# State-space loop of a two-layer trunk: rotated products summed on GpSimd, 24 output products per chunk, another order of the half units

## What was changed

GpSimd adds the two products of the second rotation, the second one with its two halves exchanged, in place, after each chunk's turn, under a semaphore of its own. TensorE then needs 8 direct and 16 output products per chunk in place of 8 and 32. The half unit of the gated projection stands ahead of the output products in TensorE's program.

```diff
+        s5_sum = sem("s5_sum")
...
             def s5_out(c):
-                pe.wait_ge(s5_p, c + 1)
+                pe.wait_ge(s5_sum, c + 1)
                 if c >= 1:
                     pe.wait_ge(s5_ge, c)
...
-                    for k, w, m in ((0, 0, 0), (0, 1, 1), (1, 1, 0), (1, 0, 1)):
+                    for k in range(2):
                         for g in range(2):
                             own = slice(64 * g, 64 * g + 64)
                             n = S_OUT + (2 * t + k) * HD
-                            last = mm(y_bank()[own, t, :], slot_of(c)[own, n:n + HD], pp[own, c % 2, w, t, m, 0:NC4],
-                                      start=False, stop=((k, m) == (1, 1)))
+                            last = mm(y_bank()[own, t, :], slot_of(c)[own, n:n + HD], pp[own, c % 2, 0, t, k, 0:NC4],
+                                      start=False, stop=(k == 1))
...
             for c in range(1, KC):
                 if c + 1 < KC:
                     s5_in(c + 1)
-                s5_out(c - 1)
                 if c >= 8:
                     glu_piece(c - 8)
+                s5_out(c - 1)
...
+            def s5_unturned(c):
+
+                pool.wait_ge(s5_p, c + 1)
+                both = pp[:, c % 2, :, :, :, 1:NC4 + 1]
+                tt(both[:, 0], both[:, 0], both[:, 1, :, ::-1, :], ALU.add).then_inc(s5_sum, 1)
...
             for c in range(KC):
                 s5_turned(c)
+                if c >= 1:
+                    s5_unturned(c - 1)
                 if c + 2 < KC:
                     s5_input(c + 2)
                 if c >= 4:
                     s5_low(c - 4)
+            s5_unturned(KC - 1)
```

## The computation

```python
# layer 1: grouped complex-diagonal state-space model, 128 groups of 16 channels, 64 complex states each
def s5_grouped(u, lam_re, lam_im, log_step, b_re, b_im, c_re, c_im, d_skip):
    lam_bar = jnp.exp(lam * step)
    bu = jnp.einsum('blgh,gph->blgp', uf.astype(jnp.complex64), b_bar)
    _, h = lax.associative_scan(_linear_combine, (a, bu), axis=1)      # a = lam_bar at every frame
    y = jnp.real(jnp.einsum('blgp,ghp->blgh', h, c)) + d_skip * uf
...
y = s5_grouped(h, ...)
g = jax.nn.gelu(y) @ w_glu[j]
val, gate = jnp.split(g, 2, axis=-1)
x = x + val * jax.nn.sigmoid(gate)
```

## Where the time went without the edit

| | before |
|---|---|
| median of 3 runs | 2118.88 us (2114.79 to 2119.39) |
| profiled execution, its own time | 2116.3 us |
| its span | 2114.5 us |
| TensorE busy | 2038.8 us (96%) |
| VectorE busy | 1345.4 us (64%) |
| ScalarE busy | 941.2 us (45%) |
| GpSimd busy | 736.7 us (35%) |
| mean granted TensorE clock | 0.984 |

### Profiler output for the unedited kernel

How to read it: one execution, slowest core, us unless ns; L and a number is a source line. 1 busy time by engine, 2 the same in 40 slices (tenths; PEclk the granted TensorE clock), 3 DMA queues, 4 the chain that set the end, 5 groups by cost and what they waited for, 6 DMA issues and landing times.

```text
span 2114.5 us, 38021 instructions
## 1 busy us (share of the span) xinstructions
PE 2038.8 (96%) x13955; PEld 1760.9 (83%) x13955; DVE 1345.4 (64%) x1515; ACT 941.2 (45%) x1244; POOL 736.7 (35%) x1084
## 2 busy tenths in 40 slices
PE   8989699999999999999996999999999999999998
PEld 7778588888887888888885888888888888888887
DVE  6876667755674567567656766676556656655653
ACT  6345544444443444444452344444444444444443
POOL 2152126988898898881134501000000000000000
PEclk9999899999999999999997999999999999999999
DMA  7534475666665666577785665655665665655653
GB/s 213 168 103 130 114 204 175 197 197 208 193 207 176 211 191 210 190 234 228 249 287 171 210 190 169 199 182 179 194 185 178 194 186 176 193 188 177 191 189 130
DMA packets 374602, 399.99 MB, mean 189 GB/s; under 512 B 23152, under 2 KB 367488, under 8 KB 370400
## 3 DMA queue, kind: packets, MB, share of 16 engines
q1 hardware_dynamic: 366912, 371.77, 56.6%
q0 software_dynamic: 5216, 24.52, 3.6%
q10 hardware_dynamic: 2368, 2.24, 0.3%
HBM read 371.87 MB, written 25.17 MB: 188 GB/s over the span
## 4 chain that ended last, share of the span: by engine, by line
PE 68%; POOL 19%; DVE 5%; issue 4%; ACT 2%; DMA 1%; ACTq 0%; DVEq 0%; POOLq 0%
PE ps L605 41%; PE ps L607 21%; POOL stg L1901 2%; POOL t L1899 2%; POOL t L1900 2%; POOL stg L1902 2%; DVE Wl L1291 1%; POOL t L1897 1%; POOL t L1898 1%; PE px L887 1%; ACT Wh L969 1%; PE px L869 1%; POOL stg L1904 1%; POOL bp L1876 1%; PE ps L906 1%
## 5 line engine op out<-in xcount | busy, mean ns | idle before, releaser
L605 PE MATMUL ps<-A,Wh 128*128 128x512 f32 x5152 | 1815.9, 401 | 21.7 <-DVE A L1615 17.7
L607 PE MATMUL ps<-A,Wl 128*128 128x256 f32 x5152 | 1397.0, 281 | 0.0
L1291 DVE TENSOR_TENSOR Wl<-raw,Wh 128x1024 fp32r<-128x1024 f32 x660 | 838.4, 1282 | 606.2 <-ACT Wh L969 599.9
L605 PEld LDWEIGHTS ps<-A,Wh 128*128 128x128 f32 x5152 | 953.2, 189 | 235.6 <-issue 21.6
L969 ACT ACTIVATE Wh<-raw 128x1024 fp32r<-128x1024 f32 x660 | 689.1, 1057 | 785.4 <-PE ps L607 517.5
L607 PEld LDWEIGHTS ps<-A,Wl 128*128 128x128 f32 x5152 | 976.3, 190 | 29.3
L1791 POOL TENSOR_TENSOR sq<-xT 128x512 f32 (+1 forms) x24 | 31.4, 1309 | 324.8 <-DVE xT L1716 152.7
L1127 ACT ACTIVATE A<-cross 128x512 f32 (+1 forms) x64 | 40.4, 632 | 207.4 <-DVE cross L1631 207.4
L1362 DVE TENSOR_TENSOR cross<-ps,cross 128x512 f32<-128x512 f32 x163 | 111.3, 683 | 9.4 <-ACT cross L973 9.2
L973 ACT ACTIVATE cross<-ps 128x512 f32<-128x512 f32 x165 | 96.0, 582 | 12.7 <-PE ps L605 9.6
L1634 DVE TENSOR_TENSOR A<-cross,A 128x512 f32 (+1 forms) x64 | 46.2, 721 | 57.4 <-ACT A L1127 57.4
(11 more groups left out here) (320 smaller groups left out, 1274.6 us busy)
## 6 DMA issues: line engine op xcount, KB each, us to landing
raw<-in_w_up_dram SPq DMA_DIRECT2D x256, 512.0 KB, 3.9
raw<-in_w_down_dram SPq DMA_DIRECT2D x256, 512.0 KB, 4.3
raw<-in_w_glu_dram SPq DMA_DIRECT2D x64, 512.0 KB, 4.5
raw<-in_w_in_e_dram SPq DMA_DIRECT2D x52, 512.0 KB, 3.9
raw<-in_w_out_e_dram SPq DMA_DIRECT2D x32, 512.0 KB, 4.8
s_params<-stg POOLq DMA_DIRECT2D x16, 1024.0 KB, 6.0
slot<-s_params SPq DMA_DIRECT2D x13, 1024.0 KB, 6.9
slot_last<-s_params SPq DMA_DIRECT2D x3, 1024.0 KB, 7.4
```

What stands on the lines that cost most here:

```text
L605: wide = lambda: mm(ps[:, b + t, :], Wh[:, s, c, cols], A[:, k, :], start=(n == 0), stop=(n == KC - 1))
L607: half = lambda: mm(ps[:, b + t, 0:L], Wl[:, s, c, cols], A[:, k, 0:L], start=False, stop=False)
L1291: tt(Wl[:, s], raw[:, s], Wh[:, s].bitcast(F32), ALU.subtract).then_inc(lo_split, 1)
```

## A guess before measuring

TensorE was taken to bound the loop's second half, with VectorE the next limit, and not its first half. Winning 4 to 5 us and losing 2 to 3 gave 2118.9 - 2 = 2117 us, range 2111 to 2123 in 8 of 10.

## Timing with the edit

New time over old: 1.0062, so slower.

The changed kernel takes 2130.06 us (median of 4 runs, 2127.07 to 2132.15) against 2117.2 us before (4 runs): a ratio of 1.0062, 95% interval 1.0047 to 1.0077. It is slower by some 13 us, and the whole difference lies in the loop.

The account below looks back on a forecast made before the run.

Parts of the forecast that it names:

- 24 products take two fifths off TensorE's 2.43 us of output products: Second half of the loop, TensorE the limit: 24 in place of 40 products remove 0.97 us a chunk, leaving 4.04 us.
- GpSimd's sum would take as long as its difference, 1.27 us: On GpSimd, each chunk: the new sum has the size of its difference and so takes 1.27 us.
- the half unit, standing ahead of the outputs, would cover most of the sum: Second half of the loop: TensorE's half unit, 1.60 us, ahead of the outputs covers most of GpSimd's 1.27 us sum.
- the first half of the loop would lose 2 to 3 us and the second win 4 to 5: Whole loop: 2 to 3 us lost to the sum's delay and TensorE's pauses, 4 to 5 us won later.
- the sum would cost time by delaying the store and the load of the parameters five chunks ahead: First half of the loop: 1.27 us added between VectorE's product and the outputs delays the store and that load.
- VectorE leaves 0.65 us a chunk in the second half: Near the loop's end VectorE is busy 6.07 of 7 us, capping the gain at 0.65 us a chunk, about 5 us.
- The 2 us forecast as won in all: Whole kernel: 4 to 5 us won against 2 to 3 us lost, about 2 us net, 2118.9 to 2117 us.
- The strongest way to the other side: First half: TensorE stays at the lower clock, nothing is won back, 2124 us; slower by over 0.2% had chance 0.23.

## Looking back

### Why the prediction was wrong

The main cause: the new sum on GpSimd closes a ring through the program order of three engines. GpSimd sums; TensorE's output products wait for the sum; ScalarE's gelu waits for the products; behind the gelu in ScalarE's program stands the high part of a chunk three earlier; GpSimd's low part waits for that; and behind the low part in GpSimd's program stands the next difference, then the next sum. (The high part is the rounded copy of a result that was stored and read back, the low part what the rounding left off.) Once round takes 5.6 us, each step starting as the one before ends, against 5.0 us that TensorE needed per chunk before. Swapping two calls in ScalarE's program, so that the high part is made ahead of the gelu, took the kernel from a ratio of 1.0062 to one of 0.9983 to the kernel before, with the sum and everything else of the change in place. Leaving the sum out did nearly the same (0.9991).

Where the loop's time went can be read from the trace of the changed kernel. Its ten passes from chunk 5 to chunk 15 take 60.5 us against 51.2. Ten times the ring's 5.6 us is 56, 4.8 us more than before. In three passes TensorE was at its lower level for a part or the whole (granted clock 0.74, 0.79 and 0.50), and they took 6.35, 5.95 and 6.78 us: 2.3 us more. In two the sum ran beside VectorE's split of weights, and they took 6.8 and 6.6 us: 2.2 us more, some 0.2 us of it again the lower level (clock 0.84 in the first of the two). The rest of the loss is at the two ends of the loop. Before chunk 5 it is 2.1 us, of which 1.1 us lie in one pass that TensorE filled at its lower level (5.36 us at a clock of 0.52; before, 4.26 us at 0.99). After chunk 15 it is 3.8 us, where the last passes of the ring run on and TensorE met its lower level again (0.61 from 1209 to 1216 us, 1.00 before).

Point by point:

- That 24 products take two fifths off TensorE's 2.43 us of output products held: output products took 1.45 us.
- That GpSimd's sum would take as long as its difference, 1.27 us, held for most: the median is 1.19 us. Beside VectorE's split it was 2.2 us, three times in sixteen, which the prediction didn't count.
- That the half unit, standing ahead of the outputs, would cover most of the sum is the step that failed. The sum was booked as a delay of 1.27 us on one path, set against time in which TensorE has other work. Its place in GpSimd's program wasn't followed on: what stands behind it there, and what that waits for. TensorE waited 25.3 us for the sum in 13 pauses, up to 3.3 us each. With the outputs ahead of the half unit again the kernel was just as slow (ratio 1.0079), so the order made no difference.
- That the first half of the loop would lose 2 to 3 us and the second win 4 to 5 had the first term too small and the second one's sign wrong: in the traced executions the loop lost 6.8 us up to the difference of chunk 9, and 8.3 us behind it.
- That the sum would cost time by delaying the store and the load of the parameters five chunks ahead isn't seen. In the kernel before, once its loop had begun, TensorE paused four times ahead of its input products, 4.9 us in all, for something that the profile doesn't name; in the kernel after it had no such pause.
- That VectorE leaves 0.65 us a chunk in the second half, about 5 us in all, was meant as a bound; with the ring cut, by the high part made ahead of the gelu, a pass took 4.8 us against 5.12. The 2 us forecast as won in all are near what the change brings with the ring cut (2112.0 against 2114.9 us) or with the sum left out (2112.1). The prediction valued a loop that the change didn't produce.
- The strongest way to the other side was named as a lower clock, at 2124 us. The clock did fall, from 0.92 to 0.83 over 1118 to 1240 us. But by itself it didn't make the kernel slower: in the kernel with the high part first it was still 0.88, and that kernel was faster than before. By the passes counted above, some 3.6 of the loop's 15.2 us go with it, and a part of the 3.8 us after chunk 15 that isn't separated.

What stays open: whether the high part ahead of the gelu would help the kernel before as well wasn't tried, so how much of the 2.9 us gained by that run belongs to the swap and how much to the smaller products isn't separated. Why TensorE's clock fell in the passes where it did wasn't tested by a run of its own.

### What to carry to other kernels

When work moves to an engine with idle time, don't ask only whether the time suffices; go through that engine's program behind the new instruction and ask of each wait whether its release comes, through any engine's program order, from the new instruction of the same pass. If it does, a ring is closed, and a pass can't be shorter than the sum of its steps (5.6 us here), whatever the busy shares say. A long wait that is harmless in the trace before is the first suspect, and a reordering of two independent calls on another engine can be what opens the ring, as it did here.

### What the runs showed of the hardware

Two elementwise operations of GpSimd and VectorE, both reading and writing SBUF, took turns. The timeline of the changed kernel, difference, split and sum:

```profile
1194.42 1.28 POOL L1984 TENSOR_TENSOR zb<-ab 128x512 f32<-128x512 f32 x1
...
1194.63 2.16 DVE L1292 TENSOR_TENSOR Wl<-raw,Wh 128x1024 fp32r<-128x1024 f32 x1 [1.80 <-ACT Wh L970]
1195.66 2.16 POOL L1990 TENSOR_TENSOR pp<-pp 128x512 f32<-128x512 f32 x1
```

Alone the split takes about 1.3 us (1.31 in this kernel's next one, at 1220.79) and the sum 1.19. If the split moves only once the difference has ended (1195.70), it ends at about 1197.0 (shown: 1196.79), and if the sum moves only once the split has ended, it ends at 1196.79 + 1.19 = 1197.98 (shown: 1197.82). The Trainium skill's page "SBUF — State Buffer", section "SBUF: two separate sides", says that the two engines share one pair of ports under an exclusive lock, which VectorE also takes for an operation with two SBUF inputs against a GpSimd operation that reads SBUF, and that the loser waits for the whole instruction. The trace agrees to within 0.2 us. The split took as long in the kernel before (2.15 us, three times), beside the difference that stands there too. What the change adds is that the sum then waits for the split: here it made two passes of the ring about 1.0 us longer.
